# Cache copies of a hybrid decoder step in DRAM pieces of twelve rows instead of three

## The edit

The three places that cut a cache into pieces of `3 * row` elements cut it into pieces of `COPY_ROWS * row` elements, with `COPY_ROWS = 12`. A piece of a D cache is then 24 KB instead of 6 KB, and one of the A cache 12 KB instead of 3 KB. The outer count of a copy's access pattern becomes a quarter of what it was: 96 to 24 (rows 0 to 288), 64 to 16 (rows 288 to 480), 160 to 40 and 176 to 44 (the two long ones), 32 to 8 (the two 128-row caches). Bytes, order, queues and semaphores stay.

```diff
     n = (w - NS) // 48 * 48
-    eng.dma_start(dst[:, 0:n * row].rearrange("b (a f) -> a b f", f=3 * row),
-                  old[:, NS * row:(NS + n) * row].rearrange("b (a f) -> a b f", f=3 * row)).then_inc(copies, 16)
+    eng.dma_start(dst[:, 0:n * row].rearrange("b (a f) -> a b f", f=COPY_ROWS * row),
+                  old[:, NS * row:(NS + n) * row].rearrange("b (a f) -> a b f", f=COPY_ROWS * row)).then_inc(copies, 16)
     eng.dma_start(dst[:, n * row:(w - NS) * row], old[:, (NS + n) * row:w * row]).then_inc(copies, 16)
 
 
 SHORT_SPLIT, SHORT_END = 288, 480
+COPY_ROWS = 12
...
     if (hi - lo) % 48 == 0:
-        to, at = [ap.rearrange("b (a f) -> a b f", f=3 * row) for ap in (to, at)]
+        to, at = [ap.rearrange("b (a f) -> a b f", f=COPY_ROWS * row) for ap in (to, at)]
     eng.dma_start(to, at).then_inc(copies, 16)
```

## What the kernel has to compute

```python
def dilated_sample(q, k, v, caches, table):
    for g, (win, dil) in enumerate(D_PAIRS):          # ((128, 1), (512, 4), (2048, 16))
        cache = caches[g].astype(k.dtype)             # (8, min(win, 1024), 2, 4, 64)
        wc = cache.shape[1]                           # 128, 512, 1024 rows of 2 KB (f32)
        ...                                           # attention over the cache and the new keys
        new_rows = jnp.stack([k[:, :, g], v[:, :, g]], axis=2)
        news.append(jnp.concatenate([cache, new_rows], axis=1)[:, -wc:])
    return combine_dilations(outs, lses), news
```

## Baseline

| | before |
|---|---|
| median of 3 runs (lowest to highest) | 604.95 us (601.84 to 610.06) |
| profiled execution | 602.84 us, span 600.4 us |
| TensorE busy | 574.6 us, 96% |
| VectorE / ScalarE / GpSimd busy | 245.9 / 154.0 / 66.5 us |
| granted TensorE clock, mean | 0.992 |
| DMA moved | 208.94 MB in 39930 packets, mean 348 GB/s |

### Its profile

The page is one execution under the profiler, slowest core; times in us unless marked ns, Lnnn a source line. Parts: engine busy times, 40 slices in busy tenths (PEclk is TensorE's granted clock), DMA queues, the critical chain, the costliest instruction groups (busy, mean ns, idle before and its releaser), DMA issues. The chain is left out here.

```text
span 600.4 us, 8599 instructions
## 1 busy us (share of the span) xinstructions
PE 574.6 (96%) x3470; PEld 326.0 (54%) x3470; DVE 245.9 (41%) x598; ACT 154.0 (26%) x329; POOL 66.5 (11%) x113
## 2 busy tenths in 40 slices
PE   6999999999989999998999999999999999999893
PEld 5677877545733333335977555667645733333330
DVE  5999674212743211127451605260113751211126
ACT  6132175221300111024234203254013301010022
POOL 5700700000022210000100001000000021200000
PEclk9899999999999999999999999999999999999997
DMA  9985899399989999999899998999699879999972
GB/s 340 403 323 55 168 408 337 130 421 421 395 340 418 419 421 421 405 263 423 351 422 329 407 404 295 316 339 422 274 404 419 328 293 412 421 420 422 419 220 90
DMA packets 39930, 208.94 MB, mean 348 GB/s; under 512 B 12819, under 2 KB 14547, under 8 KB 23920
## 3 DMA queue, kind: packets, MB, share of 16 engines
q1 hardware_dynamic: 30416, 169.92, 73.0%
q0 software_dynamic: 7872, 34.53, 16.2%
q10 hardware_dynamic: 1600, 3.90, 1.7%
HBM read 198.76 MB, written 43.74 MB: 404 GB/s over the span
## 5 line engine op out<-in xcount | busy, mean ns | idle before, releaser
L1388 PE MATMUL bank<-arena 128*64 128x512 f32 x272 | 81.8, 598 | 2.3 <-issue 2.3
L1388 PE MATMUL bank<-ring,arena 128*64 128x512 f32 x240 | 74.6, 598 | 0.5 <-DVE arena L1700 0.5
L2150 PE MATMUL bank<-arena,ring 128*128 128x320 f32 x256 | 71.6, 434 | 0.0
L2150 PEld LDWEIGHTS bank<-arena,ring 128*128 128x128 f32 x256 | 48.0, 190 | 21.3 <-issue 1.6
L1314 PE MATMUL bank<-ring,arena 128*128 128x512 f32 x104 | 45.4, 594 | 1.0 <-PEq L447 0.6
L558 PE MATMUL bank<-xnT,ring 128*128 128x320 f32 x144 | 41.1, 447 | 0.5 <-DVE xnT L876 0.5
L1388 PEld LDWEIGHTS bank<-arena 128*64 128x64 f32 x272 | 23.4, 136 | 32.3 <-issue 32.1
L1419 PE MATMUL bank<-arena 128*64 128x512 f32 x136 | 39.8, 594 | 0.7 <-ACT arena L1607 0.7
L1820 DVE COPY arena<-bank 128x512 f32<-128x512 f32 x14 | 9.7, 691 | 70.8 <-PE bank L1419 70.8
L1388 PEld LDWEIGHTS bank<-ring,arena 128*64 128x64 f32 x240 | 21.2, 136 | 30.1 <-issue 29.8
L1419 PE MATMUL bank<-ring,arena 128*64 128x512 f32 x120 | 36.1, 593 | 0.7 <-ACT arena L1607 0.7
(11 more groups left out here) (447 smaller groups left out, 846.1 us busy)
## 6 DMA issues: line engine op xcount, KB each, us to landing
arena<-in_w_moe SPq DMA_DIRECT2D x51, 1024.0 KB, 19.1
ring<-in_w_moe SPq DMA_DIRECT2D x45, 1024.0 KB, 16.3
arena<-in_stream_b SPq DMA_DIRECT2D x4, 2560.0 KB, 14.8
out_o_d_old<-in_cache_d_g POOLq DMA_DIRECT2D x1, 8448.0 KB, 30.2
arena<-in_stream_a SPq DMA_DIRECT2D x4, 2048.0 KB, 11.2
out_o_d_old<-in_cache_d_g POOLq DMA_DIRECT2D x1, 7680.0 KB, 41.1
out_o_d_old<-in_cache_d_g SPq DMA_DIRECT2D x1, 4608.0 KB, 37.6
ring<-in_w_out_even SPq DMA_DIRECT2D x2, 2048.0 KB, 14.4
```

The source lines that it names most:

```text
L1388: last = nc.tensor.matmul(c.bank[2 + j % 2][half, :], xgT[:, j % 2, q, half], w[i][:, q, :], start=(q == 0), stop=(q == KC - 1))
L2150: last = nc.tensor.matmul(bank(name)[:, 0:TOK], w[:, k, i * P:(i + 1) * P], xnT[:, k, :], start=(k == 0), stop=(k == KC - 1))
```

## Expected

The prediction took TensorE, busy 96% of the span, to set the time where the copies run. It summed 605.0 us - 1 (fewer descriptors) + 2.5 (first copy) = 606.5 us, range 601 to 619 us.

## On the chip

New time over old: 1.0192, so slower.

With pieces of twelve rows the kernel took 615.79 us (median of 4 runs, 613.0 to 617.02) beside 603.39 us of the kernel before (median of 4, 600.48 to 610.06): ratio 1.0192, 95% interval 1.0146 to 1.0238. It is slower by 12.4 us; the interval leaves open whether by more than 2%. The bytes, the 8599 instructions and their order are the same. The profiled execution took 616.77 us, with a span of 614.4 us.

A forecast was written before the change was run, and what follows sets the result against it.

The forecast's parts named there:

- fewer descriptors bring at most 1 us: All cache copies: removing three of four descriptors of about 25 MB gains little, allowed 1 us.
- the uneven spread is absorbed: Two long copies: landings grow at most to 66 and 44 us on 10 and 11 engines; late expert loads not delayed.
- the first copy costs 2 to 3 us: First copy, ahead of small input loads on SyncE's queue: 3.9 us more on 12 engines, mostly absorbed; 0 to 4 allowed.
- The rival: Projection or expert weights delayed by surplus DMA work: end 15 us later, 620 us; slower by over 2% given 0.21.
- the central figure: Whole kernel: 1.5 us slower, from 1 us gained on descriptors and 2.5 us lost at the first copy.
- the sum of 606.5 us: Whole kernel: predicted time, 605.0 - 1 + 2.5 = 606.5 us; within 2% given 0.76.

## Review

### Why the range held, and which steps were wrong

**The main cause.** The kernel with pieces of twelve rows is slower (ratio 1.0192, 603.39 to 615.79 us) mainly because the copy of rows 0 to 480 of the long cache is spread unevenly over the DMA engines. Its outer count went from 160 to 40. It then took 53.7 us instead of 41.1, DMA stood at a share of 0.62 in 315 to 325 us instead of 1.00, two streams of cached keys issued beside it landed in 17.9 and 21.1 us instead of 11.5 and 14.5, and TensorE waited 2.4 + 3.6 us for them. With the change in this copy alone the kernel took 611.44 us, ratio 1.0126 (1.0038 to 1.0215). With pieces even larger (30 KB) but an outer count of 32 for this copy, and counts that are multiples of 16 for all, the kernel took 605.0 us, ratio 0.9991 (0.9944 to 1.0037), and the wait was gone. With the old 6 KB pieces in this copy, but spread unevenly, it came back: TensorE waited 5.3 us in the one profile, an execution of 615.28 us beside a median of 609.36, and the ratio was 1.0048 (1.0004 to 1.0092). The Trainium skill, DMA: Bandwidth & Descriptors, section on why a DMA increments its semaphore by 16, has the number of engines as the largest number up to 16 that divides the slowest dimension. By that rule 40 gives 10 and 24 gives 12 engines, and the trace agrees: where a copy was most of what DMA had to do, its share was 0.62 to 0.66 and 0.72 to 0.77, against 0.625 and 0.75.

**That fewer descriptors bring at most 1 us, as the bytes already go at 408 to 425 GB/s.** The time agrees: with large pieces evenly spread the ratio was 0.9991 (0.9944 to 1.0037), so no gain can be shown. The reason was not right. Where a copy in 6 KB pieces was most of what DMA had to do (32 to 40 and 315 to 335 us), it moved 332 to 351 GB/s at a share of 0.97 to 1.03. And the first long copy, which landed in 38.7 to 41.1 us in four profiles with 6 KB pieces, landed in 35.8 us with pieces of 30 KB evenly spread. So the copy itself did gain some 3 to 5 us; the time did not, as TensorE was busy 96% of the span and did not wait for the copy.

**That the uneven spread is absorbed.** This is the step that failed. The prediction took the room of DMA behind the *last* large copy (share 0.74 in 420 to 440 us and 0.80 in 480 to 500 us, 9 us together) as room for both long copies. For the last copy that was right: with it and the small ones changed alone the kernel took 603.9 us beside 605.92. But the *first* long copy has no such room behind it. Before the change DMA was full from 295 to 355 us, with shares of 0.97 to 1.01, and in that stretch two streams of keys are loaded, each with a deadline. The first was issued at 335.8 us, landed 11.5 us later at 347.3 and was read at 351.3; the second was issued at 342.6, landed 14.5 us later at 357.1 and was read at 357.6 us. The slack was 4.0 and 0.5 us. With the change they took 6.4 and 6.6 us longer. The prediction had bounded the landing of this copy at 66 us, where it was 53.7, and gave the wait that comes of it 0 us; in the ledger of the two traces it is 7.5 us, 5.9 of waiting and 1.4 of matmuls at the lower clock behind the gaps.

**That the first copy costs 2 to 3 us.** The size was near, by luck, as the reason was wrong. TensorE waited 3.5 us for `u_rows`, with 1.5 us more at the lower clock. The prediction let the loads of `u_rows` stand behind the copy on SyncE's queue and derived a delay of 3.9 us from 12 engines instead of 16, on a transfer of 11.5 us; the copy took 37.6 us from issue to landing. But with this copy in 6 KB pieces and outer count 24, the share was as low (0.77 to 0.79) and there was no wait at all; the kernel took 603.14 us beside 605.92 (this copy went out as four DMAs there). What counts here is the size of the pieces: the 160 KB stores of `u_rows` on ScalarE's queue, which share the engines with the copy, landed in 6.4 to 8.0 us in every run with 6 KB pieces in it, and in 11.7 to 12.1 us in every run with 24 or 36 KB pieces, evenly spread or not. The loads were held up by these stores and not by the copy ahead of them on the queue: SyncE waited for the stores until 46.6 us, 44.2 before, and then issued the loads. In time the piece is small: changed alone, this copy gave a ratio of 1.0027 (0.9985 to 1.0069), which does not show a loss. With 36 KB pieces evenly spread the wait was 1.6 us, with 24 KB unevenly spread 3.3 to 3.5 us, one profile each; so the spread may add to it once the pieces are large.

**The rival, a loss of 15 us as surplus DMA work reaches TensorE,** was nearer to the 12.4 us measured than the 1.5 us of the central figure. Its mechanism is the true one for the first long copy, though what came late was the streamed keys and not the projection or expert weights; for the second long copy it did not come about. The measured time lies in the range of 601 to 619 us only because the rival had been given room in it, not because the sum of 606.5 us was sound.

**What stays open.** The three partial changes together make 0.27 + 1.26 - 0.41 = 1.1%, and the whole 1.9%. Their intervals allow the difference, and whether the waits reinforce each other was not tried. Nor is a time on record of all copies in the old pieces with the new outer counts, which would separate size and spread for the whole. In the first long copy, uneven spread with small pieces cost 0.48% and with large ones 1.26%; the intervals overlap, so whether the size adds to it is open.

Some of what the two traces differ in comes and goes without the change. The first projection started 2.7 us earlier, as 48 matmuls ahead of it took 5.82 us instead of 8.41; they took 5.82 us too with only the first long copy changed, which is issued at 295 us. The 1.8 us of lower clock in expert layer 0 are in none of the other profiles. In the profile with the first copy in four DMAs of small pieces the granted clock was 0.73 in 90 to 105 us, where it was 1.00 before, with no new wait ahead of it, and 32 matmuls took 3.68 us instead of 1.97. The last gap, in expert layer 1, was 4.1 us in the profile after and 2.3 us before, and the last sums came another 3.3 us later; but it was 4.4 us in the profiles of five kernels with a part of the change, two of which lost no time (the first copy in four DMAs, and the other copies alone). So this part is not shown to come from the change.

### What to carry to other kernels

When a DMA is cut anew, look at its outer count before the size of its pieces: a multiple of 16 kept DMA full, while 24, 40 and 44 left a fifth to over a third of it idle, with the same bytes. A copy off the critical path still has a price where a load with a deadline runs beside or behind it; look for the slack of the *next* such load (when its buffer comes free, when it is read, how long it takes to land) and not for idle DMA some 100 us later. And a small transfer that something waits for should not meet large pieces of a bulk copy: with 24 KB instead of 6 KB pieces its landing went from 8 to 12 us.

### What the runs showed of the hardware

- How unevenly a DRAM to DRAM copy is spread over the engines could be read from the mean DMA share in stretches of 4 to 15 us where it is most of the work: 0.62 to 0.66 (outer count 40), 0.68 (44), 0.72 to 0.81 (24), 0.90 and more with multiples of 16. A share can read above 1 (1.16 in one stretch of 4 us), so small differences mean little. The reading held for copies issued by SyncE and by GpSimd.
- Stores of 160 KB from another queue landed in 6.4 to 8.0 us beside a copy in 6 KB pieces and in 11.7 to 12.1 us beside one in 24 or 36 KB pieces.
- A gap of 3.5 us on TensorE cost 1.5 us more behind it: 128 matmuls took 5.48 us instead of 3.93, with the granted clock at 0.89 over 45 to 60 us. Behind a gap of 2.4 us 16 matmuls took 1.92 us, as without one.
